# A two-layer hybrid trunk: norm gain folded into the scaling, ones products inside waits, and four pieces of work moved on their engines

## The chip, the cores and the metric

The kernel runs on one core of a Trainium2 chip. A core has a matrix engine (TensorE, PE), a vector engine (VectorE, DVE), an activation engine (ScalarE, ACT), a general engine (GpSimd, POOL) and a sync engine (SyncE, SP) that here only issues transfers. Each runs its own list of instructions in order and waits on semaphores that the others raise. The metric is the device time of one launch in microseconds, as the median of several runs. The trace comes from one profiled execution.

## The reference

320 tokens (256 of a new sequence, and 8 sequences of 8 new tokens each) of width 1024 go through two layers. Each layer mixes the tokens in two recurrent branches, merges them, adds the result to the scaled input, norms, applies a feed-forward part (layer 0 dense, layer 1 the best two of eight experts), adds and norms again.

```python
def layer_norm(x, g, b):
    mu = jnp.mean(xf, -1, keepdims=True)
    xc = xf - mu
    var = jnp.mean(xc * xc, -1, keepdims=True)
    return (xc * lax.rsqrt(var + EPS) * g + b).astype(x.dtype)
...
aq, af, ai, ag, bu, bv, bo, big, bfg, ga, gb = jnp.split(x @ w_in, ...)
o_a, s_new = hgrn2_scan(q_a, key_a, log_f, v_a, s_hgrn)     # decayed key-value state, 8 heads
y_a = (rms_norm_heads(o_a, a_norm_g) * silu(ag)) @ w_pa
u, conv_new = causal_conv(bu, conv_buf, conv_w, conv_b)     # width 4
h_b, c_new, n_new, m_new = mlstm_scan(q_b, k_b, v_b, i_pre, log_fg, c_m, n_m, m_m)   # 4 heads
y_b = (sigmoid(bo) * layer_norm_heads(h_b, b_norm_g)) @ w_pb
out = (sigmoid(ga) * y_a + sigmoid(gb) * y_b) @ w_o
...
x = layer_norm(ALPHA * x + mixed, ln1_g[l], ln1_b[l])
x = layer_norm(ALPHA * x + ff, ln2_g[l], ln2_b[l])
```

## The kernel before

Activations lie with the width on the 128 partitions: eight pieces (k = 0 to 7) of 128 by 320 tokens, `x1T[:, k, :]`. All products are full fp32 quality out of three faster ones: a value is split into a rounded part ("high") and what is left ("rest"), and a product is high x high + high x rest + rest x high (L598 to L600 for the token-still form with 512 columns, L604 to L606 for the turned form with 320). So each weight unit of 1 MB is loaded by SP, rounded by ACT (`unit_high`, L1261 for the mixer, L1371 for the dense part), and its rest is taken by DVE (`unit_rest`, L1783; `dense_rest`, L1923). The order of everything on each engine is written out by hand, and a table `HIGHS_AFTER` says behind which product a unit's rounding stands on ACT and DVE. A unit's place is loaded again only when its last product (or, for a recurrent state, the store of the updated state) is done.

A layer runs in this order: the projections `f` and `q`; two level stretches (`hf` 0 and 1, four heads each) that compute the exact decayed attention of the first branch; the first branch's recurrent states; the convolution and second branch; gates and outputs `pa`, `pb`; the output projection `wo`; norm 1; the feed-forward part; norm 2.

- **Level stretch.** For each level ACT computes two exponentials (`decays`, L1333 and L1335), DVE adds to the running exponents (`update`, L1858, L1862) and multiplies the operands (`operands`, L1850), and PE takes small products (L705, L710). Between two levels PE runs one "filler", a piece of a projection that is due anyway (`fillers(hf)`: 18 in the first stretch of a layer, 30 in the second). ACT empties each filler's result in `step()`, and a rounding can stand behind it.
- **States.** Eight sequences' states of the first branch come in four pairs, each 1 MB. `hgrn_state(u)` (L2231) updates pair u on DVE with 16 instructions, POOL stores it, and the place is free for another load. Pairs 2 and 3 are loaded where 0 and 1 lay. Around the four updates DVE runs the convolution, one tap j after another (L2249, L2251).
- **Roots.** `roots()` (L1643) takes eight square roots on ACT from PE's sums (L800).
- **Outputs of the second branch.** `mlstm_rest(h)` (L2396) takes the rest of head h, a fourth of the inputs of the product `pb`.
- **Norm.** PE multiplies the token sum `xsum` by a matrix of ones (`width_mean`, L982). DVE subtracts the mean from the eight pieces (L1905), ACT squares them (L1350), PE sums the squares (`width_sums`, L977), ACT takes the root (L1352), DVE the reciprocal (L1914) and scales (L1917). ACT then applies gain and shift (L1356) and, in layer 0, rounds the result (L1362); DVE takes the rest (L1930 for norm 1, L2491 for norm 2). In layer 0's norm 1 two dense units are rounded just ahead of the squares. Behind layer 1's norm 1 stand the router's products with eight columns (L1097).

## Time and profile before

| what | value |
|---|---|
| median of the timed runs | 2277.36 us (3 runs, 2277.05 to 2282.12) |
| profiled execution, time | 2269.59 us |
| profiled execution, span of the trace | 2267.4 us |
| mean granted clock of TensorE | 0.969 of full |
| busy in the span | PE 94%, DVE 69%, ACT 50%, POOL 5% |
| moved | 474.44 MB, 209 GB/s mean |

The span is what the trace covers; the execution's own time has 2.2 us around it. Shares are means over stages with different limits: about the last third of the span is the expert part, and the edits lie in the mixers and norms ahead of it.

### The profile page before, as it was taken

What the parts mean: (1) busy time and instruction counts of PE and PEld (TensorE: products, weight loads), DVE (VectorE), ACT (ScalarE), POOL (GpSimd) and SP (SyncE); (2) the same over time, 40 slices, a digit from 0 to 9 for tenths busy, and PEclk for the clock granted to TensorE, in tenths of its full rate; (3) what the DMA queues carried; (4) which work ended last, traced back from release to release, by engine and by line L of the source; (5) the groups of instructions that cost most, each with busy time, mean ns of one, the idle gap of its engine ahead of it and who ended that gap; (6) DMA issues with size and microseconds to landing.
All of it is one profiled execution on the core that took longest, in us unless ns stands there. A gap on an engine that the chain in (4) does not pass through costs nothing.

```text
span 2267.4 us, 34022 instructions
## 1 busy us (share of the span) xinstructions
PE 2127.9 (94%) x14450; PEld 1856.1 (82%) x14450; DVE 1561.0 (69%) x1796; ACT 1144.6 (50%) x1139; POOL 107.3 (5%) x177
## 2 busy tenths in 40 slices
PE   7889999999899978989999998999999999999995
PEld 7778768889899977877678897788888888888884
DVE  5655846866544446567458574879898898979796
ACT  6453334333433336543332332667676676767673
POOL 1001021000000010011120000000000000000000
PEclk9999999999899989999999998999999999999998
DMA  6233525845244423335428643899898998989992
GB/s 179 91 101 108 172 94 185 286 149 168 75 150 149 131 92 102 116 90 173 124 81 272 223 137 130 289 326 366 320 360 325 332 356 311 366 319 361 316 366 78
DMA packets 290518, 474.44 MB, mean 209 GB/s; under 512 B 17963, under 2 KB 160571, under 8 KB 290361
## 3 DMA queue, kind: packets, MB, share of 16 engines
q1 hardware_dynamic: 280668, 445.45, 57.8%
q0 software_dynamic: 9600, 26.75, 3.5%
q8 instruction: 116, 1.90, 0.3%
q14 instruction: 42, 0.34, 0.0%
q10 hardware_dynamic: 92, 0.00, 0.0%
HBM read 440.14 MB, written 29.92 MB: 207 GB/s over the span
## 4 chain that ended last, share of the span: by engine, by line
PE 81%; DVE 8%; ACT 5%; DMA 4%; issue 2%; SPq 0%; DVEq 0%; ACTq 0%
PE bank L598 12%; PE bank L600 12%; PE bank L599 12%; PE bank L604 10%; PE bank L606 10%; PE bank L605 10%; PE bank L1006 2%; ACT mixer_high L1261 2%; DMA weights<-in_w_in 2%; PE bank L843 1%; PE bank L977 1%; PE bank L1055 1%; DMA out_hgrn_sample<-weights 1%; DVE arena L1850 1%; PE bank L870 1%
## 5 line engine op out<-in xcount | busy, mean ns | idle before, releaser
L1973 DVE TENSOR_TENSOR unit_rest<-weights,unit_high 128x2048 fp32r<-128x2048 f32 x198 | 452.2, 2289 | 85.2 <-ACT unit_high L1395 84.3
L1395 ACT ACTIVATE unit_high<-weights 128x2048 fp32r<-128x2048 f32 x198 | 380.5, 1925 | 154.8 <-PE bank L600 154.8
L1783 DVE TENSOR_TENSOR mixer_rest<-weights,mixer_high 128x2048 fp32r<-128x2048 f32 x90 | 205.6, 2288 | 144.2 <-ACT mixer_high L1261 144.1
L604 PE MATMUL bank<-tokens_in_high,mixer_high 128*128 128x320 f32 x896 | 285.4, 319 | 14.6 <-DVE tokens_in_rest L2491 6.8
L598 PE MATMUL bank<-unit_high,tokens_high 128*128 128x512 f32 (+1 forms) x768 | 290.8, 379 | 2.0 <-DVE tokens_rest L1979 2.0
L600 PE MATMUL bank<-unit_high,tokens_rest 128*128 128x512 f32 (+1 forms) x768 | 286.4, 373 | 0.0
L599 PE MATMUL bank<-unit_rest,tokens_high 128*128 128x512 f32 (+1 forms) x768 | 286.1, 373 | 0.0
L606 PE MATMUL bank<-tokens_in_high,mixer_rest 128*128 128x320 f32 x896 | 279.5, 312 | 0.0
L605 PE MATMUL bank<-tokens_in_rest,mixer_high 128*128 128x320 f32 x896 | 279.4, 312 | 0.0
L1261 ACT ACTIVATE mixer_high<-weights 128x2048 fp32r<-128x2048 f32 x90 | 171.5, 1908 | 130.8 <-PE bank L606 56.4
L604 PEld LDWEIGHTS bank<-tokens_in_high,mixer_high 128*128 128x128 f32 x896 | 170.7, 191 | 22.9 <-DVE tokens_in_rest L2491 7.6
L1973 DVE TENSOR_TENSOR unit_rest<-arena,unit_high 128x2048 fp32r<-128x2048 f32 x66 | 150.9, 2290 | 29.5 <-ACT unit_high L1395 29.3
L605 PEld LDWEIGHTS bank<-tokens_in_rest,mixer_high 128*128 128x128 f32 x896 | 170.8, 191 | 0.2
L606 PEld LDWEIGHTS bank<-tokens_in_high,mixer_rest 128*128 128x128 f32 x896 | 170.5, 190 | 0.0
L598 PEld LDWEIGHTS bank<-unit_high,tokens_high 128*128 128x128 f32 x768 | 145.1, 189 | 26.7 <-DVE tokens_rest L1979 2.1
L600 PEld LDWEIGHTS bank<-unit_high,tokens_rest 128*128 128x128 f32 x768 | 144.9, 189 | 26.1
L599 PEld LDWEIGHTS bank<-unit_rest,tokens_high 128*128 128x128 f32 x768 | 145.3, 189 | 24.3
L1395 ACT ACTIVATE unit_high<-arena 128x2048 fp32r<-128x2048 f32 x66 | 126.8, 1923 | 53.1 <-PE bank L600 53.1
L598 PE MATMUL bank<-unit_high,hidden_high 128*128 128x512 f32 x352 | 137.1, 390 | 1.1 <-DVE hidden_rest L1997 1.1
L600 PE MATMUL bank<-unit_high,hidden_rest 128*128 128x512 f32 x352 | 137.3, 390 | 0.0
L599 PE MATMUL bank<-unit_rest,hidden_high 128*128 128x512 f32 x352 | 137.0, 389 | 0.0
L604 PE MATMUL bank<-dense_x_high,dense_high 128*128 128x320 f32 x352 | 110.4, 314 | 7.3 <-DVE dense_x_rest L1930 7.3
(437 smaller groups left out, 4101.3 us busy)
## 6 DMA issues: line engine op xcount, KB each, us to landing
weights<-in_w_in SPq DMA_DIRECT2D x72, 1024.0 KB, 5.8
weights<-in_w_ex_gate SPq DMA_DIRECT2D x67, 1024.0 KB, 6.6
weights<-in_w_ex_up SPq DMA_DIRECT2D x66, 1024.0 KB, 6.4
weights<-in_w_ex_down SPq DMA_DIRECT2D x65, 1024.0 KB, 6.8
arena<-in_w_ex_down SPq DMA_DIRECT2D x23, 1024.0 KB, 6.9
arena<-in_w_ex_up SPq DMA_DIRECT2D x22, 1024.0 KB, 6.5
arena<-in_w_ex_gate SPq DMA_DIRECT2D x21, 1024.0 KB, 6.6
weights<-in_w_ff_gate SPq DMA_DIRECT2D x11, 1024.0 KB, 5.3
```

Of the source, the lines that this page charges most:

```text
L598: nc.tensor.matmul(out, xh, wh, start=start, stop=False)
L599: nc.tensor.matmul(out, xh, wl, start=False, stop=False)
L600: return nc.tensor.matmul(out, xl, wh, start=False, stop=stop)
L604: nc.tensor.matmul(out, wh, xh, start=start, stop=False)
L605: nc.tensor.matmul(out, wh, xl, start=False, stop=False)
L606: return nc.tensor.matmul(out, wl, xh, start=False, stop=stop)
L843: nc.tensor.matmul(out[:, 0:T], w[:, c, :], uS[:, c, :], start=True, stop=True)\
L1006: nc.tensor.matmul(bank[5 + k // 4][:, chunk(k % 4)], xtk[:, t, chunk(k)], selm[x % 2][:, t, :], start=t == 0, stop=t == 2)
L1261: nc.scalar.activation(split_at_home(l, *u)[0], place_, ACT.Copy).then_inc(*ac_s.done("unit high", l, *u))
L1395: nc.scalar.activation(high[n % MOE_SPLIT], raw[n % MOE_RAW], ACT.Copy).then_inc(mo_high, 1)
L1783: nc.vector.tensor_tensor(wl, unit_at(l, *u)[0], wh, ALU.subtract).then_inc(*dv_s.done("unit rest", l, *u))
L1973: nc.vector.tensor_tensor(rest[n % MOE_SPLIT], raw[n % MOE_RAW], high[n % MOE_SPLIT], ALU.subtract)\
```

## The change

Six edits, none of which changes what is computed but for rounding.

1. **Ones products.** `spin(out, n)` multiplies the ones matrix with the identity n times into a bank that is overwritten later. Eight, three, three and twelve stand at the start, five ahead of each variance sum, and 4 + 9 + 5 behind it, the nine behind the wait for the root and the five behind that for the first scaled piece.
2. **Level decays.** The exponentials of level 1 go ahead of the second filler's evacuation on ACT.
3. **First states.** `hgrn_state(0)` goes ahead of the convolution's first tap on DVE.
4. **Roots.** `roots()` goes ahead of the rounding that stood before it on ACT.
5. **Outputs by head.** PE waits for each head's rest where its first piece is used, and the rests of heads 2 and 3 stand ahead of the last but one gate of `pa` instead of behind the last.
6. **Norm folding.** The mean is summed by PE from the sum of seven pieces and the eighth piece. The residual input (high and rest) is put together ahead of the `wo` product, so that one instruction is left behind it. DVE's scaling takes the gain as well, ACT writes the shifted and rounded tokens in one instruction, and DVE takes the rest from the unshifted ones. The shift of the residual itself (`shifted`) is done by ACT during the dense part. One of two dense roundings moves behind the squares.

```diff
+            def spin(out, n):
+                for _ in range(n):
+                    nc.tensor.matmul(out[:, 0:P], ones, ident, start=True, stop=True)
+            def spin_to_normed(l, which):
+                out = of(l, "mu" + which)
+                spin(out, 4)
+                pe.wait_ge(*ac_s.at("free", l, "var" + which))
+                spin(out, 9)
+                pe.wait_ge(*dv_s.at("nrm" + which, l, 0))
+                spin(out, 5)
...
+            def width_mean(l, name, summed, last):
+                out = claim(pe, "M", l, name)[:, 0:T]
+                pe.wait_ge(*summed)
+                nc.tensor.matmul(out, ones, xsum, start=True, stop=False)
+                pe.wait_ge(*last)
+                nc.tensor.matmul(out, ones, x1T[:, KC - 1, :], start=False, stop=True).then_inc(*pe_s.done(name, l))
...
-                pe.wait_ge(load[("x", "x1", "x2")[t]], 16)
                 for i in range(2):
                     out = claim(pe, "M", 0, "xin", t, i)
+                    if i == 0:
+                        spin(out, 8 if t == 0 else 3)
+                        pe.wait_ge(load[("x", "x1", "x2")[t]], 16)
...
-                for h in range(HB):
-                    pe.wait_ge(*dv_s.at("hB rest", l, h))
-                for name, sh, sl, ready in (("pb", hBh, hBl, None), ("wo", mgh, mgl, "merged rest")):
+                for name, sh, sl, ready in (("pb", hBh, hBl, "hB rest"), ("wo", mgh, mgl, "merged rest")):
...
+                if l == 0 and which == "1":
+                    dense_high(1)
                 act.wait_ge(*pe_s.at("var" + which, l))
...
-                    nc.scalar.activation(dst[:, k, :], src[:, k, :], ACT.Identity,
-                                         scale=par[:, k, PAR["g" + which] + l:PAR["g" + which] + l + 1],
-                                         bias=par[:, k, PAR["b" + which] + l:PAR["b" + which] + l + 1])\
-                        .then_inc(*ac_s.done("ln" + which, l, k))
                     if l == 0:
-                        act.wait_ge(*ac_s.last())
-                        nc.scalar.activation((x1h if which == "1" else xh)[:, k, :], dst[:, k, :], ACT.Copy)\
+                        nc.scalar.activation((x1h if which == "1" else xh)[:, k, :], src[:, k, :], ACT.Identity, bias=shift_)\
                             .then_inc(*ac_s.done("x high " + which, l, k))
...
+            def shifted(l, k):
+                act.wait_ge(ff_x, k + 1)
+                nc.scalar.activation(x1T[:, k, :], x1T[:, k, :], ACT.Identity, bias=par[:, k, PAR["b1"] + l:PAR["b1"] + l + 1])\
+                    .then_inc(*ac_s.done("ln1", l, k))
...
                     step()
+                    decays(l, hf, 1)
                     step()
                     for lv in range(-1, LEVELS):
-                        if 0 <= lv < LEVELS - 1:
+                        if 1 <= lv < LEVELS - 1:
                             decays(l, hf, lv + 1)
...
+                    if (name, i, part) == ("ga", 0, 0):
+                        roots()
                     for w in HIGHS_AFTER.get((name, i, part), []):
                         unit_high(l, w)
-                    if (name, i, part) == ("ga", 0, 0):
-                        roots()
...
-                    nc.vector.tensor_tensor(src[:, k, :], src[:, k, :], rstd, ALU.mult).then_inc(*dv_s.done("nrm" + which, l, k))
+                    nc.vector.scalar_tensor_tensor(src[:, k, :], src[:, k, :], col("g" + which, l, k), rstd, ALU.mult, ALU.mult)\
+                        .then_inc(*dv_s.done("nrm" + which, l, k))
...
-                    nc.vector.tensor_tensor(x1l[:, k, :], x1T[:, k, :], x1h[:, k, :], ALU.subtract).then_inc(ff_x, 1)
+                    nc.vector.scalar_tensor_tensor(x1l[:, k, :], x1T[:, k, :], col("b1", l, k), x1h[:, k, :], ALU.add, ALU.subtract)\
+                        .then_inc(ff_x, 1)
...
+                    dve.wait_ge(*ac_s.at("ln1", 0, 4 * half + c))
...
                 for j in range(CW):
+                    if j == 0:
+                        hgrn_state(0)
...
-                    hgrn_state(j)
+                    if j > 0:
+                        hgrn_state(j)
...
-                    if (name, i, part) == ("pa", 1, 1):
-                        mlstm_rest(2)
-                        mlstm_rest(3)
+                            if k == 6:
+                                mlstm_rest(2)
+                                mlstm_rest(3)
...
-                        nc.vector.scalar_tensor_tensor(x1T[:, k, :], xl[:, k, :], ALPHA, of(l, "wo", i, m)[:, 0:T],
+                        if k == 0:
+                            nc.vector.tensor_tensor(x1T[:, 0, :], xl[:, 0, :], xh[:, 0, :], ALU.add).then_inc(*dv_s.done())
+                        settle()
+                        nc.vector.scalar_tensor_tensor(x1T[:, k, :], x1T[:, k, :], ALPHA, of(l, "wo", i, m)[:, 0:T],
                                                        ALU.mult, ALU.add).then_inc(*free(dv_s, l, "wo", i, m))
...
-                        nc.vector.scalar_tensor_tensor(x1T[:, k, :], xh[:, k, :], ALPHA, x1T[:, k, :], ALU.mult, ALU.add)\
-                            .then_inc(*dv_s.done("res1", l, k))
```

The other places follow from these: norm 2's rest takes its shift in the same way (`col("b2", l, k)`), the dense part's residual sum stops at the seventh piece, and POOL waits for the rounded tokens of layer 1 instead of the plain ones.

ACT at the start of the first level stretch, before. `mixer_high_57` and `_58` are two roundings, L1333 and L1335 the exponentials, L1243 the evacuation of a filler:

```order
L1261 ACTIVATE mixer_high_57<-weights 128x2048
L1261 ACTIVATE mixer_high_58<-weights 128x2048
L1333 ACT_TABLE_LOAD
L1333 ACTIVATE arena<-arena 128x320x2
L1335 ACTIVATE arena<-arena 128x320x2
L1243 ACTIVATE arena<-bank 128x512
L1333 ACTIVATE arena<-arena 128x160x4
```

The same place after the change; L1280 is the rounding, L1352 and L1354 the exponentials, L1262 the evacuation:

```order
L1280 ACTIVATE mixer_high_57<-weights 128x2048
L1352 ACT_TABLE_LOAD
L1352 ACTIVATE arena<-arena 128x320x2
L1354 ACTIVATE arena<-arena 128x320x2
L1280 ACTIVATE mixer_high_58<-weights 128x2048
L1262 ACTIVATE arena<-bank 128x512
L1352 ACTIVATE arena<-arena 128x160x4
```

The table load and the first two exponentials now stand ahead of the second rounding.

PE at norm 1 of layer 0, before: the last products of `wo`, the mean (L982), the variance sum (L977), and the first products of the dense part.

```order
L606 MATMUL bank<-merged_high,mixer_rest_64 128x320
L982 MATMUL bank<-arena 128x320
L977 MATMUL bank<-arena 128x320 x8
L604 MATMUL bank<-dense_x_high,dense_high_75 128x320
L605 MATMUL bank<-dense_x_rest,dense_high_75 128x320
```

The same place after; L999 and L1001 are the mean, L984 the ones products, L978 the variance sum:

```order
L606 MATMUL bank<-merged_high,mixer_rest_64 128x320
L999 MATMUL bank<-arena 128x320
L1001 MATMUL bank<-arena 128x320
L984 MATMUL bank<-arena 128x128 x5
L978 MATMUL bank<-arena 128x320 x8
L984 MATMUL bank<-arena 128x128 x18
L604 MATMUL bank<-dense_x_high,dense_high_75 128x320
L605 MATMUL bank<-dense_x_rest,dense_high_75 128x320
```

The mean is two products, and 5 and 18 ones products stand on both sides of the variance sum.

ACT at the roots of layer 0, before: evacuations of gates (L1684), a rounding (L1261), the roots (L1643) and two rows for the normaliser.

```order
L1684 ACT_TABLE_LOAD
L1684 ACTIVATE arena<-bank 128x320 x2
L1261 ACTIVATE mixer_high_61<-weights 128x2048
L1643 ACT_TABLE_LOAD
L1643 ACTIVATE arena<-bank,arena 128x320 x8
L1649 ACTIVATE arena<-bank 64x128
L1650 ACTIVATE arena<-bank 8x128
```

The same place after (L1713, L1672, L1678, L1679 and L1280 in the same roles):

```order
L1713 ACT_TABLE_LOAD
L1713 ACTIVATE arena<-bank 128x320 x2
L1672 ACT_TABLE_LOAD
L1672 ACTIVATE arena<-bank,arena 128x320 x8
L1678 ACTIVATE arena<-bank 64x128
L1679 ACTIVATE arena<-bank 8x128
L1280 ACTIVATE mixer_high_61<-weights 128x2048
```

The rounding moved behind the roots and the two rows.

## Rows read from the trace of the kernel before

**Rows 1.** The page, part 1: engine, busy us (share of the span), instructions.
```profile
PE 2127.9 (94%) x14450; PEld 1856.1 (82%) x14450; DVE 1561.0 (69%) x1796; ACT 1144.6 (50%) x1139; POOL 107.3 (5%) x177
```

**Rows 2.** PE's waits by line: engine, line, releaser: us in total, times, longest.
```profile
PE bank L705 <- DVE arena L1850: 24.5, 12, 4.4
PE bank L604 <- DVE dense_x_rest L1930: 7.3, 2, 6.6
PE bank L763 <- DMA weights<-in_state_hgrn: 4.8, 2, 2.4
PE bank L604 <- DVE mlstm_out_rest L2396: 4.7, 2, 2.4
PE bank L800 <- ACT arena L1643: 4.0, 2, 2.0
```

**Rows 3.** Windows: length, busy us (records) of each engine, granted clock, DMA share, GB/s.
```profile
59.22:62.26 3.04, 3.04 (x20) 2.18 (x12) 0.00 (x0) 3.01 (x3) 0.00 (x0) 1.00 0.86 260
67.81:72.96 5.15, 5.15 (x26) 3.84 (x22) 4.90 (x6) 0.00 (x0) 0.00 (x0) 0.55 0.00 0
72.50:151.00 78.50, 70.55 (x826) 63.78 (x825) 44.59 (x62) 45.33 (x55) 3.48 (x3) 1.00 0.36 112
239.09:250.60 11.51, 11.51 (x101) 8.71 (x100) 10.27 (x34) 5.18 (x6) 1.48 (x2) 1.00 0.74 238
252.94:269.13 16.19, 16.19 (x100) 12.50 (x100) 9.31 (x33) 1.91 (x1) 1.15 (x1) 0.68 0.78 242
565.95:572.89 6.94, 6.94 (x16) 4.31 (x16) 2.49 (x2) 2.37 (x7) 0.00 (x0) 0.65 0.00 0
1396.65:1406.68 10.03, 10.03 (x49) 9.64 (x50) 2.12 (x6) 3.68 (x7) 0.00 (x0) 0.51 0.01 2
```

**Rows 4.** Timeline, first level stretch: start, us, engine, line, [idle before <- releaser].
```profile
52.86 1.90 ACT L1261 ACTIVATE mixer_high<-weights 128x2048 fp32r<-128x2048 f32 x1
60.56 1.28 ACT L1333 ACT_TABLE_LOAD   x1
64.97 1.55 DVE L1850 TENSOR_TENSOR arena<-arena 128x640 f32<-128x640 f32 x2
66.58 1.08 PE L705 MATMUL bank<-arena 128*32 128x32 f32 x64 [4.33 <-DVE arena L1850]
```

**Rows 5.** Timeline at the recurrent states of layer 0, DVE, SP's queue and PE.
```profile
229.33 4.45 DVE L2249 TENSOR_SCALAR arena<-arena 128x256 f32<-128x256 f32 x16
233.70 4.21 DVE L2231 SCALAR_TENSOR_TENSOR weights<-weights,arena,bank 128x128 f32<-128x128 f32 x16
240.14 4.82 DVE L2251 SCALAR_TENSOR_TENSOR arena<-arena 128x256 f32<-128x256 f32 x16
246.68 0.70 SPq L2633 DMA_DIRECT2D weights<-in_state_hgrn  x1
256.53 0.70 SPq L2633 DMA_DIRECT2D weights<-in_state_hgrn  x1
252.94 1.60 PE L763 MATMUL bank<-weights,arena 128*32 128x128 f32 x32 [2.34 <-DMA weights<-in_state_hgrn]
```

**Rows 6.** Timeline of ACT at the roots, layer 0.
```profile
355.74 1.90 ACT L1261 ACTIVATE mixer_high<-weights 128x2048 fp32r<-128x2048 f32 x1
357.65 1.28 ACT L1643 ACT_TABLE_LOAD   x1
```

**Rows 7.** Timeline of ACT and DVE at norm 1, layer 0.
```profile
561.73 3.71 ACT L1371 ACTIVATE dense_high<-weights 128x2048 fp32r<-128x2048 f32 x2 [20.35 <-DVE arena L2478]
576.20 0.65 ACT L1356 ACTIVATE arena<-arena 128x320 f32<-128x320 f32 x1 [2.75 <-DVE arena L1917]
576.88 0.47 ACT L1362 ACTIVATE dense_x_high<-arena 128x320 fp32r<-128x320 f32 x1
575.67 3.30 DVE L1917 TENSOR_TENSOR arena<-arena 128x320 f32<-128x320 f32 x8
```

**Rows 8.** Timeline of PE at the start.
```profile
4.51 1.94 PE L1129 MATMUL bank<-arena 128*128 128x128 f32 x8 [4.51 <-DMA arena<-in_x_prompt]
```

More of the change, by code:

```diff
@@ L1714, in _ @@
                     act.wait_ge(*dv_s.at("res1", l, KC - 1))
[L1715 to L1716 removed]
+                    dense_high(0)
                 norm(l, "1", x1T, x1T)
                 if l % 2 == 0:
[L1719 removed]
+                    dense(l)
                     for w in range(HOMES):
```

51 lines of the change are left out of this document (28 added, 23 removed).

## The prediction

> **What bounds the kernel now.** I read the page's busy line first. TensorE (PE) is busy 2127.9 us, 94% of the span [rows 1], so at most 2267.4 - 2127.9 = 139.5 us of PE idle time can be won, plus what a lower clock costs. Next I read whom PE waits for [rows 2]. The largest item is 24.5 us in twelve waits for the level operands (L705 on L1850), and behind it stand the wait for the rounded rests of the normed tokens (7.3, nearly all of it one wait of 6.6) and pairs of waits, one per layer: for a recurrent state (4.8), for the last heads' rests (4.7) and for the roots' ACT instruction (4.0). The edits stand at just these places. Third, I cut stretches out and read the granted clock beside the time [rows 3]. The reader is to see that a wait costs twice: the first filler of the level stretch takes 3.04 us at a granted clock of 1.00, and the one right after the 4.33 us wait takes 5.15 at 0.55; the state stage 239.09 to 250.60 takes 11.51 us at 1.00, its twin after a 2.34 us wait takes 16.19 at 0.68. 1.00 is 2.4 GHz, and the lower level is 1.2.
>
> **Level decays, ahead of a filler.** Before, the table load of the first level's exponentials starts at 60.56, because the ACT rounding of a weight unit ahead of it waited for PE; the operands are done at 64.97 + 1.55 = 66.52, and PE starts at 66.58 after 4.33 us [rows 4]. From table load to operands that is 5.96 us. The change issues the exponentials right behind the rounding before that one, which ended at 52.86 + 1.90 = 54.8, so the operands are due at about 54.8 + 6.0 = 60.8, ahead of the end of PE's filler at 62.26 [rows 3]. The wait goes (4.35 on average), and with it 5.15 - 3.04 = 2.1 of slow filler: 6.45 per stretch, four stretches (two layers, two halves). What is late next are the later levels' operands: their eight waits are 24.5 - 4 x 4.35 = 7.1 us already, 1.8 per stretch [rows 2], and no longer have a slow filler to hide under. I give back 1.8 per stretch: 4 x (6.45 - 1.8) = **-18.5**; ends -24 (nothing comes back) and -12 (3.4 come back). The second rounding is now behind the exponentials, and its DVE rest behind the operands; PE needs that unit only several fillers later.
>
> **First states ahead of the convolution.** The third pair of states (two sequences a load) uses the place of the first, so its load waits for the store of the first updated pair. Before, DVE runs 16 convolution instructions (4.45 us) ahead of the 16 state updates (4.21) [rows 5]. The updates end at 237.9, the load is issued at 246.68, and PE starts at 252.94 after 2.34 us. With the updates first, the store and the load come up to 4.4 us earlier, which covers 2.34. The saving per layer is 2.34 + (16.19 - 11.51) = 7.0 [rows 3]. What is late next is the fourth pair: its load was issued at 256.53, and with the 252.94 - 246.68 = 6.26 us of the third it lands at 262.8; on DVE the second updates now end some 0.4 later. PE, now unhindered, wants it at 250.60 + 11.51 = 262.1, so a new wait of about 1.1. 2 x (7.0 - 1.1) = **-11.8**; ends -14, and -3 (that wait drops the clock again, 4.7 each, the slow stage merely moving on).
>
> **Roots ahead of a rounding.** ACT ran the rounding at 355.74, then the table load at 357.65 [rows 6]; PE waits 2.0 us for the first root in either layer [rows 2]. Swapped, the load stands 1.91 us earlier: 2 x 1.9 = **-3.8** (ends -4.0, and 0 should the delayed rounding, now some 5 us later, be wanted at once). The skipped unit's users are fillers behind the convolution of roots and a load, which cover it.
>
> **Outputs by head.** PE held the whole next projection for the rests of all four heads: 4.7 us in two waits [rows 2]. Now the first six eighths need only heads that are done, and the two last rests go ahead of one product's evacuation. **-4.7**; ends -4.7 and -2.
>
> **Norm folding, with ones products in the waits.** Three norms are on the path: two of layer 0, and the first of layer 1, ahead of the router.
> - Norm 1, layer 0 [rows 7]. One of the two roundings (3.71 us for two) that stood ahead of the squares moves behind them, and the last add of the token sum becomes a product. Together these start the variance sum about 2.3 us earlier (an estimate: one rounding of 1.85 and an add of 0.5). Its 16 records took 6.94 us at a granted clock of 0.65, having begun low after PE's wait [rows 3]; with five ones products ahead of them I count 6.94 x 0.65 = 4.5. So the square root, the reciprocal and the scaling begin 2.3 + 2.4 = 4.7 earlier. Then ACT needs one instruction for each eighth instead of two (0.65 + 0.47, which paces PE's first gate tile; the two overlap a little, so I take 1.05 before and 0.7 after, with the rounding of a weight that stands among them on DVE): 8 x 0.35 = 2.8. Total -7.5 if the clock holds, -4.4 if it falls in the two idle pieces around the first dense product. I take -5.9.
> - Norm 2 keeps its start, since the next layer's roundings still hold its squares: 2.4 from the variance sum and 2.8 from pace, -5.2, or -3.3 without the clock; I take -4.3.
> - The router's norm: 0.5 and 0.6 around the mean, 2.1 in the variance sum (an estimate, a little below that of norm 1), and 48 records of eight columns that took 10.03 us at 0.51 [rows 3], where 10.03 x 0.51 = 5.1 would do: 4.9. -8.1, ends -11 and -3.
> Sum **-18.3**. The gain factor joins the scaling for free if a VectorE instruction with two tensor sources and a column costs what the plain product costs: 3.30 us for eight [rows 7]. The nearest row, the convolution's later taps (L2251, two tensor sources and a column), takes 4.82 for 16 against 4.45 for its one-source form [rows 5], so at most a twelfth more. The added ACT shift of the residual (eight short instructions) lies in the dense stage where ACT has gaps; hidden, and the residual's added wait for it with it. The last five ones products begin at the first scaled eighth; ten records at 0.12 to 0.24 [rows 8] are done 1.2 to 2.4 us later, while the first rest cannot come before all eight are scaled (3.30), so they hold nothing up. The Trainium skill speaks against it: "Vector Engine (DVE) Microarchitecture Reference", section "Points that are easy to get wrong", says that this form with two SBUF sources that are not bf16 runs at half throughput. The 4.82 against 4.45 above does not show it.
>
> **Ones products at the start.** Eight of them (two records each) stand ahead of the first transposes, whose own eight records took 1.94 us cold, 0.24 each [rows 8]. Sixteen cold records are 3.9 us, partly inside the 4.51 us wait for the tokens: I put the delay at 1.5. They return a higher clock in the first projection, at most about the 2.4 that a variance sum loses to the clock, I take 1.5. **0**; ends -2.4 and +3.9.
>
> **Sum.** -18.5 - 11.8 - 3.8 - 4.7 - 18.3 + 0 = -57.1 us. The profiled execution took 2269.6, so about 2212.5 profiled; the median of the timed runs is 2277.4, 7.8 above the profiled one, so **2220 us**. No edit lies in the expert stage, the last third of the span.
>
> **Rivals.**
> 1. The clock does not hold: ones products don't keep it and the new short waits drop it, as the 2.34 us wait did. Then the three variance sums (2.4, 2.4 and 2.1), the router's columns (4.9) and one slow filler per stretch (4 x 2.1) stay: 20.2 back, 2240. For it: clock 0.55 and 0.68 behind short waits [rows 3]. Against: from 72.50 to 151.00 PE is idle for 78.50 - 70.55 = 8 us in all, small waits for operands among it, at a granted clock of 1.00 throughout [rows 3].
> 2. The state stall moves to the fourth pair in full: 1.5 us more wait and 4.7 of clock per layer, 12 back, 2232. For it: the 1.1 us that I find above. Against: 1.1 is half of the wait that did it before.
> 3. The scaling and the rests take twice as long: 3.3 us more ahead of each of three norms' ends, and 1.5 of pace in two: 12.9 back, 2233. Against: rows 5, as above. This is what the Trainium skill's rule (named above) would do here.
> 4. Slower than before: the level stretches run at the low clock, because the waits spread through them. A filler then costs at least 2.1 more [rows 3]. The four stretches have 96 fillers by the code (18 and 30 per layer), so from 57.1 / 2.1 = 27 slow ones the change loses; with 35 it is 2294. For it: each stretch keeps three short waits. Against: 72.50 to 151.00 again, which held the clock with such waits.
> 5. The change does little: what PE gains it waits elsewhere, for weights, whose loads are released by PE itself. Then only waits are renamed, 2270 or so. Against: in rows 2 the only loads that PE waits for are the states.
>
> **How the numbers follow.** Chances: my forecast 0.62, rival 1 0.18, rival 2 0.08, rival 3 0.05, rival 4 0.03, rival 5 0.04. The point is the first's. Its own range is 2206 to 2234, from the ends of the levels (-24, -12) and the norms, which will not all fall on one side. For 8 in 10 I go from 2203 up to 2242, which takes in rivals 1 to 3 and leaves out the slow ends. 0.3% (6.8 us) is about what a measurement of this kernel can tell from no change; faster by more takes all but rivals 4 and 5: 0.93; same 0.04; slower 0.03.
>
> **What the profile of the changed kernel would show.** Right: no wait of 4 us at the first level in any stretch, and the filler behind it at 3 us; the third states' stage at 11.5 with no wait above 1; PE's wait for the first root under 0.3; the variance sums near 4.5 us for 16 records, the router's columns near 5; the first gate tile at a pace below 0.8 us per eighth. Wrong: granted clock 0.5 to 0.6 behind the new waits (rival 1), a wait with a slow stage at the fourth states (rival 2), scaling above 5 us for eight (rival 3), slow fillers all through the level stretches (rival 4). The prediction fails most likely in the clock: half of the sum is clock and not waiting.

## The result, and the profile after

The changed kernel takes 2244.4 us (median of 4 runs, 2239.66 to 2249.42) against 2277.26 for the kernel before: a ratio of 0.9861, 95% interval 0.9836 to 0.9885. It is faster, by about 33 us, where 57 were forecast, and it lies 2.4 us above the upper end of the stated range. A control of the same kernel, run later (below), gave 0.9901, 0.9876 to 0.9927. The changed kernel's profiled execution took 2241.9 us, 27.7 less than that of the kernel before. Both kernels vary from run to run by more than the 0.3% named in the prediction: the kernel before took between 2260 and 2284 us in all the runs of this study, and their mean granted clock goes down as the time goes up.

The page's busy line, and PE's waits by line, of the changed kernel:

```profile
PE 2134.9 (95%) x14646; PEld 1869.0 (83%) x14646; DVE 1559.8 (70%) x1793; ACT 1141.1 (51%) x1131; POOL 107.1 (5%) x177
```
```profile
PE bank L705 <- DVE arena L1878: 12.7, 12, 1.5
PE bank L691 <- DVE arena L1878: 9.2, 4, 2.4
PE bank L763 <- DMA weights<-in_state_hgrn: 8.6, 2, 5.0
PE bank L941 <- DMA arena<-in_state_mlstm_c: 6.1, 4, 1.8
PE bank L604 <- DVE dense_x_rest L1959: 4.4, 2, 2.4
PE bank L941 <- DMA weights<-in_state_mlstm_c: 3.7, 2, 2.2
PE bank L800 <- ACT arena L1672: 0.4, 2, 0.2
```

Three rows of the kernel before that were not shown ahead of the prediction belong beside them: level 6's operands (L691), and the second branch's states (L941).

```profile
PE bank L691 <- DVE arena L1850: 7.0, 4, 1.8
PE bank L941 <- DMA weights<-in_state_mlstm_c: 4.0, 2, 3.3
PE bank L941 <- DMA arena<-in_state_mlstm_c: 2.0, 2, 1.6
```

Against [rows 2], the level waits at L705 fell from 24.5 to 12.7 us, the roots from 4.0 to 0.4, and the wait for the heads is gone. The norm's row fell from 7.3 to 4.4 only because ones products now stand in that wait: from the end of the variance sum to the first dense product it is 568.07 - 560.88 = 7.19 us, where it was 579.52 - 572.89 = 6.63 before. But level 6 rose from 7.0 to 9.2, the first branch's states from 4.8 to 8.6, and the second branch's from 6.0 to 9.8. The windows show what went with them (columns as in [rows 3]): the filler behind the wait at level 6; the stage of the third pair of states, and that of the fourth; norm 1's variance sum; the router's 48 records.

```profile
88.81:94.10 5.29, 5.29 (x28) 5.29 (x27) 4.46 (x5) 0.00 (x0) 0.00 (x0) 0.68 0.00 0
243.09:254.60 11.51, 11.51 (x101) 8.71 (x100) 11.47 (x34) 2.51 (x2) 1.32 (x2) 1.00 0.68 202
258.17:270.60 12.43, 12.43 (x91) 10.29 (x92) 7.58 (x29) 1.00 (x2) 1.15 (x1) 0.73 0.68 216
556.31:560.88 4.57, 4.57 (x18) 3.30 (x19) 3.92 (x6) 4.27 (x8) 0.00 (x0) 1.00 0.00 0
1369.95:1378.49 8.54, 8.54 (x51) 8.17 (x50) 2.10 (x6) 2.56 (x6) 0.00 (x0) 0.63 0.00 0
```

The variance sum holds the high clock (4.57 us). The fourth pair's stage is where the low clock is now (0.73), and the third pair's takes 11.51 at 1.00 as forecast. The filler behind level 6, which from its start to that of the next level took 98.23 - 94.60 = 3.63 us before, takes 93.94 - 88.81 = 5.13 (starts in the timeline).

Where each stage's time went is read from the start of the same instruction in several traces. Starts in us; the last column is the best version, which comes below:

| marker (engine, what) | before | changed | control | two undone | best |
|---|---|---|---|---|---|
| ACT, exponentials ahead of layer 0's levels | 51.68 | 50.69 | 50.44 | 49.70 | 50.35 |
| ACT, last evacuation of its second stretch | 183.99 | 176.56 | 174.88 | 175.72 | 175.38 |
| PE, first sums for the roots | 355.20 | 347.41 | 345.68 | 342.80 | 339.37 |
| ACT, gate behind the second branch's states | 443.72 | 439.08 | 440.41 | 431.95 | 427.94 |
| ACT, first merged rounding | 508.97 | 502.36 | 503.69 | 496.80 | 491.21 |
| ACT, first rounded hidden values | 591.72 | 579.81 | 581.12 | 572.71 | 567.87 |
| PE, variance sum of norm 2 | 822.00 | 810.00 | 811.32 | 802.90 | 798.05 |
| ACT, exponentials ahead of layer 1's levels | 869.58 | 854.65 | 855.97 | 847.81 | 844.38 |
| ACT, last evacuation of its second stretch | 1000.31 | 978.85 | 983.05 | 973.69 | 965.88 |
| ACT, evacuation between states and roots | 1128.52 | 1107.98 | 1112.67 | 1100.99 | 1086.97 |
| ACT, rounding behind the second branch's states | 1311.77 | 1289.88 | 1294.44 | 1285.55 | 1266.06 |
| ACT, first merged rounding | 1331.18 | 1307.32 | 1311.88 | 1302.99 | 1283.50 |
| ACT, router's tokens in rows | 1407.76 | 1379.57 | 1383.78 | 1375.39 | 1356.11 |

The difference of two neighbouring rows, changed less before, is what a stage gained. Levels: (176.56 - 50.69) - (183.99 - 51.68) = -6.4 and, in layer 1, -6.5: **-13.0** (control -11.5), forecast -18.5. First branch's states, from there to the roots: -0.4 and +0.9: **+0.6** (control +1.0), forecast -11.8. Roots and second branch's states: +3.1 and -1.4: **+1.8** (control +4.7), forecast -3.8. Heads and merging: **-3.9** in both, forecast -4.7. Norms: -5.3, -3.0 and -4.3: **-12.7** (control -13.0), forecast -18.3. Start: **-1.0**, forecast 0. These make the -28.2 of the last row.

### The profile page after: what moved, and what is told of

Its sections match the earlier page's. It is cut to its first block, busy times and chain, and to the rows that moved or that the text cites. A ratio compares the mean times of both kernels' runs of the same rounds, so it can differ in the third digit from the quotient of the medians.

```text
span 2239.9 us, 34414 instructions
## 1 busy us (share of the span) xinstructions
PE 2134.9 (95%) x14646; PEld 1869.0 (83%) x14646; DVE 1559.8 (70%) x1793; ACT 1141.1 (51%) x1131; POOL 107.1 (5%) x177
## 4 chain that ended last, share of the span: by engine, by line
PE 81%; DVE 10%; DMA 4%; ACT 3%; issue 2%; POOL 0%; DVEq 0%; SPq 0%; ACTq 0%; POOLq 0%
PE bank L598 12%; PE bank L600 12%; PE bank L599 11%; PE bank L604 11%; PE bank L606 10%; PE bank L605 10%; PE bank L1024 2%; DMA weights<-in_w_in 2%; DVE mixer_rest L1811 1%; PE bank L843 1%; DVE arena L1878 1%; PE bank L1073 1%; DMA out_hgrn_sample<-weights 1%; PE bank L870 1%; DVE weights L2262 1%
## 5 line engine op out<-in xcount | busy, mean ns | idle before, releaser
L1280 ACT ACTIVATE mixer_high<-weights 128x2048 fp32r<-128x2048 f32 x90 | 171.6, 1911 | 110.6 <-PE bank L606 57.9
L604 PEld LDWEIGHTS bank<-tokens_in_high,mixer_high 128*128 128x128 f32 x896 | 170.9, 191 | 11.5 <-issue 2.7
L1262 ACT ACTIVATE arena<-bank 128x320 f32<-128x320 f32 (+2 forms) x72 | 35.1, 488 | 175.7 <-PE bank L606 95.4
```

Source lines behind the costliest of these rows:

```text
L604: nc.tensor.matmul(out, wh, xh, start=start, stop=False)
L1262: nc.scalar.activation(dst, of(l, name, i, m)[0:rows, 0:cols], ACT.Copy)\
L1280: nc.scalar.activation(split_at_home(l, *u)[0], place_, ACT.Copy).then_inc(*ac_s.done("unit high", l, *u))
```

## The experiments

All but the control and the last two kernels change the changed kernel in one place, and each was run beside the kernel before on its chip. The median of the kernel before lay between 2269.9 and 2277.3 us beside them, so the ratio is given with each time. The outputs by head and the norm folding were not undone alone; what is said of them rests on their stages.

**The first branch's states.** Theory A: the stall only moved. In the changed kernel the wait is at the fourth pair in layer 0 and in layer 1. The timeline of layer 0 there (DVE, POOL, SP's queue, PE):

```profile
226.57 5.16 DVE L2282 TENSOR_SCALAR arena<-arena 128x256 f32<-128x256 f32 x16
233.96 4.82 DVE L2284 SCALAR_TENSOR_TENSOR arena<-arena 128x256 f32<-128x256 f32 x16
238.71 4.21 DVE L2262 SCALAR_TENSOR_TENSOR weights<-weights,arena,bank 128x128 f32<-128x128 f32 x16
243.21 1.17 POOL L2609 DMA_DIRECT2D out_hgrn_sample<-weights  x1 [15.07 <-DVE weights L2262]
243.20 0.37 SPq L2671 DMA_DIRECT2D weights<-in_w_in  x1
251.77 0.70 SPq L2671 DMA_DIRECT2D weights<-in_state_hgrn  x1
258.17 1.08 PE L763 MATMUL bank<-weights,arena 128*32 128x128 f32 x32 [3.57 <-DMA weights<-in_state_hgrn]
```

The second update (238.71) stands behind two taps, 5.16 and 4.82 us. It ends at 242.92, and the fourth pair's load is issued at 251.77, 8.85 us later; in [rows 5] it was issued at 256.53, 7.4 after the update that ended at 249.1. A weight load is issued at 243.20, 0.28 us behind the update's end and beside the store, as PE starts the third pair (243.09). Before, the weight load at that point came 1.53 us behind the update's end (250.63, against 249.10). PE then waits 3.57 us. In layer 1 the load is issued 10.78 us behind its update (1044.87 to 1055.65), and PE waits 4.99.

```diff
-                    if j == 0:
-                        hgrn_state(0)
...
-                    if j > 0:
-                        hgrn_state(j)
+                    hgrn_state(j)
```

> The changed kernel with the state updates behind the convolution taps again, as before; all else as changed (2244.4 us). Theory A (the stall only moved to the fourth pair, whose store and load now hold PE 3.6 and 5.0 us and drop its clock): the edit is worth about nothing, so 2244 within 4, with PE waiting near 2.3 us for the third pair in either layer instead of 3.6 and 5.0 for the fourth. Theory B (the prediction: the edit is worth 11.8 us and the loss lies elsewhere): 2256.

Measured 2239.66 us (6 runs, 2235.36 to 2247.75), ratio 0.9855 (0.9831 to 0.9878): not slower than the changed kernel, so theory A and not B. The wait is at the third pair again:

```profile
PE bank L763 <- DMA weights<-in_state_hgrn: 4.0, 2, 2.4
```

4.0 us in all against 8.6 with the edit: 1.6 in layer 0 and 2.4 in layer 1. So with all else changed the third pair's wait in layer 0 is down from 2.3 without this edit. By the marks of the table these two stages gain 4.1 and 0.0 us against the kernel before, where the changed kernel has 0.4 and -0.9: as it stands the edit costs some 4.6 us by these traces, near the 4.7 between the medians.

```diff
                 for j in range(CW):
+                    hgrn_state(j)
                     if j == 0:
-                        hgrn_state(0)
...
-                    if j > 0:
-                        hgrn_state(j)
```

> The changed kernel with every state update ahead of its convolution tap, not the first alone. Theory A1 (the fourth pair is late because the second update stands behind a tap of 4.8 us on DVE): the second update starts 3.4 us earlier, its store no longer meets the weight load that PE releases, PE's wait for the fourth pair falls from 3.6 and 5.0 to under 1 and the clock holds: 16 us gained, about 2229. Theory A2 (it is late because stores and loads take 8 to 10 us beside the weight loads, whenever the update ends): under 5 us gained, 2240 or more.

Measured 2231.32 us (5 runs, 2226.77 to 2238.30), ratio 0.9816 (0.9791 to 0.9840). The second update, the fourth pair's load, and PE at that pair:

```profile
233.85 4.23 DVE L2262 SCALAR_TENSOR_TENSOR weights<-weights,arena,bank 128x128 f32<-128x128 f32 x16
245.11 0.70 SPq L2669 DMA_DIRECT2D weights<-in_state_hgrn  x1
254.42 1.08 PE L763 MATMUL bank<-weights,arena 128*32 128x128 f32 x32
```

The update starts 4.9 us earlier, the load is issued 7.03 us after its end (238.08 to 245.11; 6.65 in layer 1), and PE does not wait in either layer: the line of waits on these states is gone. Theory A1 holds, and A2 does not. The other traces agree that the load beside the store matters. Over both layers of the fourteen traces, from an update's end to the landing of the load into its place it takes 15.1 to 17.3 us in the 18 cases where a weight load is issued 0.3 to 0.6 us behind that end, and 13.7 to 15.1 in the 38 where it comes 1.3 to 5.1 us behind. No run took the weight load away alone. By the marks of the table this execution gains 7.2 us in either layer between the levels and the roots, near what was forecast for the edit. The whole gains 13 us beside the changed kernel by the medians, where 16 were expected; in this execution the second branch's states of layer 1 take 5 us more than in the changed kernel's, at the low clock.

**The roots and the second branch's states.** Theory C: the rounding that the roots passed has a rest on DVE, and that rest stands ahead of the first update of the second branch's states. ACT and DVE there, in the changed kernel:

```profile
353.82 1.89 ACT L1280 ACTIVATE mixer_high<-weights 128x2048 fp32r<-128x2048 f32 x1
355.75 2.29 DVE L1811 TENSOR_TENSOR mixer_rest<-weights,mixer_high 128x2048 fp32r<-128x2048 f32 x1 [8.57 <-ACT mixer_high L1280]
357.96 2.72 DVE L2413 SCALAR_TENSOR_TENSOR weights<-weights,arena,bank 128x512 f32<-128x512 f32 x4
```

DVE waits for the late rounding, takes its rest (2.29 us), and only then the update. Each of these states' places is filled again when its store is done, so every later pair of that chain starts late.

```diff
-                    if (name, i, part) == ("ga", 0, 0):
-                        roots()
                     for w in HIGHS_AFTER.get((name, i, part), []):
                         unit_high(l, w)
+                    if (name, i, part) == ("ga", 0, 0):
+                        roots()
```

> The changed kernel with the roots behind the rounding again. Theory C (what PE gained at the roots it loses at the second branch's states, since the rounding's rest now holds DVE's first update of them back by 2.3 us and PE meets the later ones of that store-and-load chain): 2244 within 3; the wait at the roots is 2.0 us again, and the waits for the second branch's states in layer 0 fall from 5.2 to about 3. Theory B: 3.8 us slower, 2248, with these waits unchanged.

Measured 2243.25 us (5 runs, 2237.55 to 2248.64), ratio 0.9871 (0.9846 to 0.9896). The wait at the roots is back, and the waits for these states fell:

```profile
PE bank L800 <- ACT arena L1672: 4.0, 2, 2.0
PE bank L941 <- DMA arena<-in_state_mlstm_c: 3.0, 2, 1.6
PE bank L941 <- DMA weights<-in_state_mlstm_c: 1.9, 2, 1.0
```

4.9 instead of 9.8 us in both layers. In this pair of traces the edit moved 3.6 us of waiting from one line to the other and 1.3 more with it. These sums vary, however. The control below, which is the changed kernel once more, has

```profile
PE bank L941 <- DMA arena<-in_state_mlstm_c: 3.5, 3, 1.3
PE bank L941 <- DMA weights<-in_state_mlstm_c: 2.0, 1, 2.0
```

for the same lines, in an execution in which PE ran at the low clock between 411 and 418 us and started on the seventh of these states of layer 0 3.4 us later, counted from the roots. What does not vary is the fourth of them in layer 0: PE waits 1.1 to 1.4 us for it in all nine traces in which the roots stand ahead of the rounding and its rest ahead of the update, and not at all in the five others. C holds for the waits. B's 3.8 us slower is within what this interval leaves open, but not its unchanged waits. By the marks, this stage takes 0.8 us more than in the kernel before with the roots undone, and 1.8 (control 4.7) with them ahead.

```diff
                         mlstm_state(i)
+                        if i == 0:
+                            for w in HIGHS_AFTER.get(("ga", 0, 0), []):
+                                unit_rest(l, w)
...
                     for w in HIGHS_AFTER.get((name, i, part), []):
-                        unit_rest(l, w)
+                        if (name, i, part) != ("ga", 0, 0):
+                            unit_rest(l, w)
```

> The changed kernel with the roots ahead, and the rest of the moved rounding taken by DVE behind the first update of the second branch's states. Theory C: that update ends 2.3 us earlier, and so does the chain behind it; the waits for these states in layer 0 fall from 5.2 to about 2, with perhaps a clock fall less: 4 to 6 us gained, 2239. Rival (the chain is bound by transfers that share the queue engines, whenever it starts): within 2 of 2244.

Measured 2241.47 us (5 runs, 2237.71 to 2246.84), ratio 0.9858 (0.9835 to 0.9881). Both gains stand at once in the waits, which is what C says:

```profile
356.60 2.72 DVE L2413 SCALAR_TENSOR_TENSOR weights<-weights,arena,bank 128x512 f32<-128x512 f32 x4 [8.46 <-PE bank L952]
PE bank L941 <- DMA weights<-in_state_mlstm_c: 1.7, 2, 0.9
PE bank L941 <- DMA arena<-in_state_mlstm_c: 1.4, 1, 1.4
PE bank L800 <- ACT arena L1672: 0.4, 2, 0.2
```

The 4 to 6 us expected in the time are not resolved: this execution spent more of its span at the low clock (mean 0.973 against 0.979).

**The levels.**

```diff
                     step()
-                    decays(l, hf, 1)
                     step()
                     for lv in range(-1, LEVELS):
-                        if 1 <= lv < LEVELS - 1:
+                        if 0 <= lv < LEVELS - 1:
```

> The changed kernel with the first level's exponentials behind the second filler again. Theory E (the levels gave 12 us, since PE now reaches level 6 sooner than its operands, waits 2.4 us there instead of 1.75 and loses the clock behind it in three of four stretches): 12 us slower than 2244.4, so 2256, with the 4.3 us waits back, the wait at level 6 back at 1.75 and no clock fall behind it. Theory B (the prediction: 18.5): 2263.

Measured 2258.02 us (11 runs, 2254.39 to 2263.65), ratio 0.9946 (0.9929 to 0.9963): 13.6 us slower by the medians, 10 to 19 by the ratios, taken against the changed kernel's two (0.9901 and 0.9861, 0.45% and 0.85% apart from it). In its trace the stretches take what they took before the change; the waits are as before:

```profile
PE bank L705 <- DVE arena L1877: 24.6, 12, 4.4
PE bank L691 <- DVE arena L1877: 7.0, 4, 1.8
```

So the edit gives the 12 to 13 us that its stages show, which is theory E's number, and the times of the whole can't exclude more.

```diff
-                        given = rests(l, hf, given, lv)
+                        if lv != 5:
+                            given = rests(l, hf, given, lv)
```

> The changed kernel with the weight rest that DVE takes ahead of level 6's update moved behind level 6's operands. Theory E: the four waits at level 6 (9.2 us in all) fall by some 2 each and the clock falls behind them go: 8 to 12 us gained, about 2234. Rival (the wait moves to the filler that needs that weight rest, or to level 7): within 3 of 2244, with a new wait of 1 to 2 us per stretch.

Measured 2244.96 us (6 runs, 2236.89 to 2247.71), ratio 0.9880 (0.9852 to 0.9908). The waits at level 6 fell by 2.2 us in all, and not by 8; no new wait came in for it:

```profile
PE bank L691 <- DVE arena L1878: 7.0, 4, 1.7
```

By the starts (50.41 to 173.54, and 852.56 to 975.52) the four stretches gained 17.0 instead of 13.0 against the kernel before, the clock falling behind two of the four waits instead of three. The timed runs don't show the 4 us. The expectation was too large: something else holds level 6 at 1.75 us each, and no run shows what.

**The ones products.**

```diff
-                for _ in range(n):
-                    nc.tensor.matmul(out[:, 0:P], ones, ident, start=True, stop=True)
+                return
```

> The changed kernel without any ones product (neither at the start nor in the norms; the results are the same, as nothing reads them). Theory F (they do what the prediction says: variance sums at the high clock): the three sums go from about 4.6 back to between 6.2 and 6.9 us and the first projection starts at the low clock: 6 to 8 us slower, about 2251. Rival (the clock in the norms follows from the shorter waits, not from the ones products): within 2 of 2244.

Measured 2256.49 us (8 runs, 2246.50 to 2260.32), ratio 0.9935 (0.9911 to 0.9958): some 12 us slower by the medians, more than either expectation. Those at the start gave nothing: the first evacuation of layer 0 starts at 21.36 us without them and at 21.69 with them. The variance sums of norms 1 and 2 in this execution:

```profile
558.29:562.84 4.55, 4.55 (x16) 2.93 (x16) 3.84 (x6) 4.17 (x8) 0.00 (x0) 1.00 0.00 0
810.50:817.35 6.85, 6.84 (x16) 4.30 (x16) 2.55 (x2) 3.66 (x8) 0.00 (x0) 0.66 0.00 0
```

Norm 1's held the high clock without any ones product, behind a wait of 1.75 us; norm 2's did not. By the marks, the three norm stages gain 6.8, 0.3 and 3.2 us here, 10.3 in all, against 12.7 in the changed kernel. So in these executions most of the norms' gain is the folding, and the ones products add some 2 us to it.

```diff
-                spin(out, 5)
                 for k in range(KC):
...
-                spin(out, 4)
-                pe.wait_ge(*ac_s.at("free", l, "var" + which))
-                spin(out, 9)
-                pe.wait_ge(*dv_s.at("nrm" + which, l, 0))
-                spin(out, 5)
+                return
```

> The changed kernel without the ones products in the norms; those at the start stay. The runs without any were 12 us slower by their median, but their profile shows only some 2 us of it in the norms. Theory F (the ones products are worth what they do in the norms, with what starts at the low clock behind them): 8 to 12 us slower than the control. Theory H (their worth is a variance sum or two and otherwise executions that differ by chance): 0 to 4 us slower than the control.

Measured 2258.39 us (9 runs, 2252.83 to 2261.58), ratio 0.9943 (0.9924 to 0.9963) against the control's 0.9901: 10 us slower by the medians, and the two sets of runs don't overlap. The ones products of the norms are what counts, and theory F's number fits. The variance sums of norms 1 and 2 without them (windows):

```profile
560.78:567.01 6.23, 6.23 (x16) 3.91 (x16) 3.84 (x6) 4.18 (x8) 0.00 (x0) 0.73 0.00 0
814.68:821.98 7.30, 7.30 (x16) 4.47 (x16) 2.54 (x2) 3.66 (x8) 0.00 (x0) 0.62 0.00 0
```

They take 6.23 and 7.30 us at 0.73 and 0.62, where the changed kernel's norm 1 takes 4.57 at 1.00. By the marks, though, only some 2 us of the 10 lie in the norms with the stages right behind them (norm 1 0.2, norm 2 with layer 1's levels 0.5, router 1.5). The rest shows in this execution as low clock in stretches that the edit does not touch, above all at the roots and second branch's states of layer 1, which take 10 us more than in the control. So F's reason is not shown, and how the ones products come to be worth 10 us is open.

Nor do they always hold the clock. In the eleven traces that have them in the norms, the sums of norm 1 and of the router's norm take 4.6 us at 1.00 each time, but that of norm 2 does so in six and takes 6.3 in five, the best version among them:

```profile
798.05:804.32 6.27, 6.27 (x18) 4.26 (x19) 2.63 (x3) 3.75 (x8) 0.00 (x0) 0.73 0.00 0
```

And the router's sum takes 4.55 us at 1.00 in both kernels without them.

```diff
                                               start=k == 0 and t == 0, stop=k == KC - 1, skip_group_check=True)
+                    spin(of(l, "var1"), 2)
```

> The changed kernel with two ones products behind each eighth of the router's eight-column products. Theory G (the clock falls there because these narrow products leave the engine little to do, though it never waits): with the ones products the stretch stays at the high clock, the 48 records plus 32 of ones take about 8.5 us as the 48 alone do now, and the 16 transposes behind them take 1.9 to 2.2 us instead of 3.8. Rival (the clock falls because of the 0.5 us wait ahead of it): the clock falls as before, and the stretch takes 4 to 7 us more.

One execution, 2247.58 us. The columns with the ones products, and the transposes behind them:

```profile
1371.88:1384.48 12.60, 12.60 (x83) 12.25 (x82) 3.04 (x11) 2.56 (x6) 0.00 (x0) 0.73 0.00 0
1384.35:1388.07 3.72, 3.71 (x17) 2.94 (x16) 1.50 (x7) 2.35 (x3) 0.00 (x0) 0.51 0.01 2
```

12.6 us at 0.73, and 3.72 for the transposes at 0.51: the clock fell after 6 us of columns and ones products in which PE never waited; with the columns alone it fell 2.2 us into them. Theory G's remedy failed, and the 4 us more are the rival's number. What lets it fall there is not settled: the engine did not idle in the stretch, and no kernel is without a wait ahead of it (0.49 us in the changed kernel, ahead of its last five ones products).

**A control, the two edits undone, and the best version.**

> The changed kernel once more, as a control on the same chip as the three beside it: a second profile of it, and its time against the kernel before in the same rounds. If the stages repeat (levels -12, states 0, roots and second states +2, norms -13 against the kernel before), the reading of the first profile stands; the time should be 26 to 34 us under the kernel before. If a stage differs by more than 3 us, that stage's number in the first profile was clock falls that vary from one execution to the next.

Measured 2248.35 us (6 runs, 2244.78 to 2250.42) against 2269.90 for the kernel before, ratio 0.9901 (0.9876 to 0.9927): 21.5 us, less than the 26 to 34 expected. Its profiled execution took 8 us more than the first. The stages repeat to 1.5 us but for two: the roots with the second branch's states (+4.7 instead of +1.8), and what lies behind the table's last row, where the control loses 3.9 more. Both hold more low clock in the control. The sum for the levels hides that layer 1's alone differ by 2.9 (-6.5 and -3.6). That is the size of what one execution's clock does to a stage.

The next kernel has the two edits that gave nothing in their old places (the diffs of the first and third experiment together).

> The changed kernel with the state updates and the roots back in their old places, the two edits that by the traces gave nothing. Theory A with C: as fast as the control or up to 5 us faster, since the third pair's wait falls to 1.6 us or stays at 2.4, and the fourth's is gone. Theory B: 15.6 us slower than the control.

Measured 2240.19 us (6 runs, 2237.36 to 2247.40), ratio 0.9880 (0.9853 to 0.9907): as fast as the control or faster by up to 10 us. Theory B's 15.6 us slower is out.

The best version has every update ahead of its tap, the rest behind the first update, and the level 6 edit.

> The changed kernel with every state update ahead of its tap, the moved rounding's rest behind the first update of the second branch's states, and the weight rest behind level 6's operands. If what each gave alone adds up (14, 2 and 4 us by their stages): about 20 us faster than the control, 2224. Rival (PE, arriving sooner, waits more for the second branch's states): 2231, no better than the state updates alone.

Measured 2220.06 us (6 runs, 2211.58 to 2226.45), ratio 0.9778 (0.9749 to 0.9807): 50 us under the kernel before and 28 under the control, where 20 were expected. Its busy line and waits:

```profile
PE 2132.7 (96%) x14646; PEld 1866.6 (84%) x14646; DVE 1560.2 (70%) x1793; ACT 1138.3 (51%) x1131; POOL 107.1 (5%) x177
```
```profile
PE bank L691 <- DVE arena L1878: 7.0, 4, 1.7
PE bank L941 <- DMA arena<-in_state_mlstm_c: 3.1, 2, 1.6
PE bank L941 <- DMA weights<-in_state_mlstm_c: 1.4, 2, 0.8
```

No wait for the first branch's states is left, and those for the second branch's are 4.5 us instead of 9.8 (5.5 in the control), though PE arrives at the roots 8 us sooner than in the changed kernel (339.37 against 347.41). By the table its levels gain 16.5 us, the first states 14.3, the roots with the second states 4.1, the heads 3.9 and the norms 11.3. That it takes the 2220 us that were forecast for the changed kernel is chance: it has two edits more, three more updates moved, and norms that still fall 7 short.

## Why the prediction was wrong

The direction was right and the size was not. Of the 29.4 us that the profiled execution fell short (2241.9 against 2212.5), the steps account so:

- **First states, the step that failed most (12.4 of 29).** "A new wait of about 1.1" at the fourth pair, and its clock held. The mechanism was named, and as rival 2 it had a chance of 0.08; it measured 3.6 and 5.0 us, with a stage at 0.73. Two things were missed. Counted from PE's start of the third pair (250.60 in the forecast, 243.09 in the trace), the second update ends 1.3 us later than before, where 0.4 was allowed; 0.7 of it is the first tap, which took 5.16 us instead of 4.45. And the issue of the load was carried over from the trace of before, 7.4 us behind its update; it came after 8.85 in layer 0, and 10.78 in layer 1, with a weight load issued beside the store. In layer 0 these two make 2.3 of the 2.5 us by which the wait passes the forecast. That the weight load is what lengthened the interval fits all traces, but no run took it away alone. Putting the other updates ahead of their taps gave the forecast 7 per layer.
- **Roots (5.6 of 29).** "The skipped unit's users are fillers behind the convolution of roots and a load, which cover it" looked for the users on PE. The user that mattered is DVE's rest of that unit, which stands ahead of the first update of a store-and-load chain. The 1.8 per layer was gained at L800; of the loss behind it, the traces show one wait at L941 in each execution and others that vary, and low clock. With the rest behind the update, the best version gains 4.1 in this stage, near the forecast 3.8.
- **Levels (5.5 of 29).** The waits came out nearly as forecast: 24.5 + 7.0 to 12.7 + 9.2 is -9.6, and the sum's waiting part was 17.4 - 7.2 = -10.2. What failed is the other part, "5.15 - 3.04 = 2.1 of slow filler" in four stretches: the clock fell again, behind the wait of 2.0 to 2.4 us at level 6, in three of four. The prediction gave back waits but no clock, and its [rows 2] leave out level 6's own row, which already held 7.0 us.
- **Norms (5.6 of 29).** Norm 1 gave -5.3 of -5.9, but in part by luck. Its variance sum starts 3.0 us earlier (2.3 forecast) and takes 2.4 less (as forecast); then 0.6 is lost up to the first dense product, and the pace of the first gate tile, forecast at 2.8, gave 0.5 (568.07 to 579.81, before 579.52 to 591.72). PE now waits 1.96 us within that tile (first row below) for the rests of the second four eighths, which stand on DVE behind a weight's rest of 2.28 us; before, that wait was 0.61 us. Norm 2 gave -3.0 of -4.3, since the scaling costs more (below) and the clock falls at the first product of the next layer. The router gave -4.3 of -8.1: the 48 records still take 8.54 us at 0.63, where the prediction expected 5.1. It counted ones products ahead of them as enough; they were not, and the experiment shows that ones products among them are not either.
- **Heads and start.** -3.9 of -4.7, and -1.0 of 0: near, as terms. The -1.0 is not the ones products' doing: without any, the start gains 1.3.
- **The scaling for free.** Eight scalings with gain take 3.79 us where the plain product took 3.30 [rows 7]: 15% more (second row below), against "at most a twelfth". The Trainium skill ("Vector Engine (DVE) Microarchitecture Reference", section "Points that are easy to get wrong") has this form at half throughput with two such sources, which by estimate would make it 6.6. The measurement decides against it here, and rival 3 with it.

```profile
572.03 0.41 PE L604 MATMUL bank<-dense_x_high,dense_high 128*128 128x320 f32 x1 [1.96 <-DVE dense_x_rest L1959]
563.67 3.79 DVE L1945 SCALAR_TENSOR_TENSOR arena<-arena 128x320 f32<-128x320 f32 x8
```

Rival 4, slower through low clock all along the level stretches, did not come: the waits spread, and the clock falls once per stretch at most. Rival 1 came in part (level 6, router). Two ends don't follow from the prediction's own numbers: the levels with nothing given back are 4 x 6.45 = 25.8 and not 24, and the first states with the clock lost again 11.8 - 9.4 = 2.4 and not 3; neither moves the point. A likely reason for the narrow range is that the ends of several terms that share a cause, PE arriving sooner at something that is loaded or updated just in time, were taken as independent; the four large ones all erred to the same side.

## What to carry to other kernels

When PE is freed from a wait ahead of a chain of update, store and load, work out the next link anew, with each list as it will stand, and don't carry its interval over from the trace of before: check which other loads will be issued beside the store. When a piece of work on one engine is moved behind another, follow its product to the other engines' lists as well, and ask what stands behind it there. The clock gained at one wait was here lost again behind the next in three of four stretches, so price the remaining waits with their clock. And a row of waits can shrink because work was put into the wait: measure the interval between the products on both sides of it.

## What the runs showed of the hardware

The same program's executions differ in how much of the span runs at the low clock: the changed kernel's two profiled executions, with almost the same idle time of PE in all (84.8 and 84.1 us), have a mean granted clock of 0.979 and 0.973 and differ by 8 us in their spans.

From the end of an update to the issue of the load into its place, with one store of 1 MB between, it took 6.5 to 7.2 us where a weight load was issued 5 us behind that end, 7.3 to 8.8 where it came 1.3 to 1.5 us behind, and 8.8 to 10.9 where it came 0.3 to 0.6 us behind (fourteen traces, both layers).

The length of one wait did not decide whether the clock fell behind it. At level 6, it fell behind two of three waits of 2.4 us and behind one of 2.0 in the changed kernel, behind two of four waits of 1.74 us with the weight rest moved, and behind none of four of 1.75 in the kernel before.

During the router's products with eight columns the clock fell although PE did not wait in them (8.54 us at 0.63), and ones products with 128 columns between them did not prevent it (12.60 at 0.73). In the norms, ones products did not keep it each time: norm 2's variance sum took 4.57 us at 1.00 in six traces with them and 6.3 at 0.73 in five.
